# A projection pair ahead of the norm's factor, and four modulation groups on VectorE

## Chip, cores and metric

One NeuronCore of a Trainium2 chip runs the whole kernel. The time is the device time of one execution in microseconds (us); the runs timed give a median. The engines are TensorE (PE, with its weight loads as PEld), VectorE (DVE), ScalarE (ACT), GpSimd (POOL) and SyncE (SP, which here only issues transfers). A row of the profile names a line of the kernel as L and its number.

## What is computed

Two transformer blocks on a sequence of 256 tokens with 1024 channels, one batch. The change lies in the second block, at both places where a norm with a modulation stands ahead of projections:

```python
def rms_norm(x, g):
    xf = x.astype(jnp.float32)
    y = xf * lax.rsqrt(jnp.mean(xf * xf, axis=-1, keepdims=True) + RMS_EPS)
    return (y * g.astype(jnp.float32)).astype(x.dtype)

def modulate(h, shift, scale):
    return h * (1 + scale[:, None, :]) + shift[:, None, :]
...
        mod = jax.nn.silu(c) @ w_ada[l] + b_ada[l]
        sh1, sc1, g1, sh2, sc2, g2 = jnp.split(mod, 6, axis=-1)
        h = modulate(rms_norm(x, norm1_g[l]), sh1, sc1)
        x = x + g1[:, None, :] * token_mixer(h, w_in[l], rel_bias, ret_gn_g[l], ret_gn_b[l],
                                             w_ret_out[l], w_att_out[l], w_o[l])
        h = modulate(rms_norm(x, norm2_g[l]), sh2, sc2)
        x = x + g2[:, None, :] * squared_relu_mlp(h, w_ff1[l], w_ff2[l])
```

`token_mixer` projects h to retention queries, keys and values, to queries, keys and values of three groups of dilated attention, and to gates; `squared_relu_mlp` is max(h·w1, 0) squared, times w2.

## The kernel before

Activations lie with channels on the 128 partitions: x is `xT`, 8 tiles (k = 0 to 7) of 128 channels by 256 tokens. Weights come in units of 128 x 2048 float32, for a 256-wide projection 8 k-tiles of 256 columns. Each unit of the later stages is split into two parts: ScalarE copies it rounded into one of a few slots `w_hi` (L1319), GpSimd subtracts that from the raw unit in four quarters into `w_lo` (L615), and TensorE takes three products for each k-tile and each half of the columns: high by high, low by high, high by low (L701, L703, L704, in a pair L737). A unit of 256 columns is 48 such matmuls of 256 columns each. The input of a projection is split the same way: `parts[:, 0]` and `parts[:, 1]`.

Every engine runs its own list in program order; they meet at semaphores. SP issues the weight loads in the order of the list `LOADS`, each behind a wait for its slot. GpSimd walks the list `SPLIT`. ScalarE converts further units whenever `passing(name)` is called. Results of projections go through three PSUM banks `pp`, in rotation.

**A norm** between two projections (called x2 ahead of block 2, x3 ahead of its MLP) runs over all engines. Behind each of four output products (`wo1_0` to `wo1_3` for x2, `wo2_0` to `wo2_3` for x3) VectorE adds the product to x (L2048, L2188), ScalarE squares two k-tiles (L1371), VectorE folds them by one addition (`fold_squares`, L2042), and TensorE sums over channels by matmuls against ones (`stream_sums`, L813). ScalarE takes the root, VectorE the reciprocal, TensorE spreads the factor of each token over 128 rows (`stream_spread`, L821); VectorE multiplies x by gain and factor (L1721), ScalarE adds the shift and rounds to the high part (L1381), VectorE makes the low part (L1707). Only then can the next projection start; at both places it is a pair of units, which runs over all high parts first (`project_two`: rq0 and rq1, or f1_0 and f1_1). To have work meanwhile TensorE computes **modulation groups** there (`ada`, L1032): the modulation is a product of silu(c) with a 1024 x 6144 matrix in 12 groups of 512 columns, ad0 to ad11, each of two units. ad8 and ad9 stand at x2, ad10 and ad11 at x3. Groups 4 to 7 are computed on VectorE (`summed_rows`, L2126 and L2132: each of 8 k-tiles times its silu column, added in PSUM), and TensorE sums their rows over partitions by 32 matmuls of two columns (`summed_columns`, group modD, L1209). Small products modB and modC fold the other groups into columns (L1039).

After x2 come 4 units rq, 4 units rk, 8 units rv (as `rv0a`, `rv0b` and so on), then four retention heads; in head h TensorE computes scores (L1228), two fills of projections from `RET_FILL`, the mixing (L1241) and transposes. Then follow dilated attention with the gates between, the output projections `wr`, `wa`, `wo2`, norm x3, and the MLP (f1, f2).

Of the kernel before, what the change touches and what calls it, by code (L numbers as in the profile page):

```python
# [55 lines left out]
RET_FILL = [x for g in range(AG) for x in ([f"aq{g}_{i}" for i in range(2)], [f"ak{g}_{i}" for i in range(2)])] + \  # L56
    [[f"av{g}"] for g in range(AG)]
# [12 lines left out]

BRANCHES = ["wr0"] + [f"wa{i}" for i in range(4)] + [f"wr{i}" for i in range(1, 4)]
# [23 lines left out]
def group_plan():  # L95
# [11 lines left out]
    out += own([f"wo1_{i}" for i in range(4)]) + [(n, parts_of(n)) for n in ("ad8", "ad9")]  # L107
    out += own(["rq0", "rq1"]) + [("modB", [])]
# [21 lines left out]
BANKED = [g for g in GROUPS if f"{g}:1" not in GROUP_AT]  # L130
# [24 lines left out]
SPLIT = [u for u in WEIGHTS if u in SPLIT_SOON or WEIGHT_AT[u] >= WEIGHT_AT["rq0"] and u[:2] != "ad"]  # L155
# [25 lines left out]
ADA_VECTOR = ("ad4a", "ad5a", "ad4b", "ad5b", "ad6a", "ad7a", "ad6b", "ad7b")  # L181
ALONE = {u: NRAW + 5 + i for i, u in enumerate(("ad9a", "ad9b", "ad10a", "ad10b", "ad11a", "ad11b") + ADA_VECTOR)}


def raw_slots_of(n, u):

    if u in ALONE:
        return [ALONE[u]]
    if n >= WEIGHT_AT["rq0"] and u in SPLIT_AT:
        return range(NRAW + sum(n >= WEIGHT_AT[start] for start in RAW_MORE))  # L190
    return EARLY if n >= WEIGHT_AT["wo1_0"] else [*range(NRAW), *EARLY]
# [15 lines left out]
def loads_after():  # L207
# [3 lines left out]
    for u in LOADS:  # L211
        before = RAW_BEFORE[WEIGHT_AT[u]]
        if before is not None:
            most = max(most, LAST_READ[WEIGHTS[before]])
        elif u in ADA_VECTOR:
# [2108 lines left out]
```

## Time and profile before

| | us |
|---|---|
| median of 3 timed runs | 930.09 |
| lowest and highest | 927.95 and 930.27 |
| the profiled execution | 938.95 |
| its span, first to last instruction | 937.2 |
| TensorE busy in it | 906.6 |
| GpSimd busy | 619.7 |
| ScalarE busy | 433.1 |
| VectorE busy | 387.1 |

The profiled execution is one run with the profiler on; the others carry no profile. Busy times are unions of an engine's instructions. A matmul of 256 columns has a duration of about 0.28 us, but the next one starts 0.117 us after it: what a matmul costs in a stream is the distance between starts. The granted clock is given as a share of 2.4 GHz.

### The profile page before, as it was taken

To read this page: it belongs to the slowest core of one execution; us is meant where nothing else is said; L and a number is where in the kernel's file an instruction comes from. 1 tells how busy PE (TensorE), PEld (TensorE's weight loads), DVE (VectorE), ACT (ScalarE), POOL (GpSimd) and SP (SyncE) were. 2 spreads that over 40 slices of the span, in tenths; PEclk is the share of its full clock that TensorE was granted. 3 is DMA by queue.
4 is the path that set the end of the run, shared out by engine and by line. 5 is a ranking of instruction groups with operands and counts; after the bars stand their busy time and mean duration, and the time that the engine had idled before them with its cause. 6 is when DMAs were issued, how large, how long until landed. Compare 5 with 4: busy or idle time off the path is not lost.

```text
span 937.2 us, 16644 instructions
## 1 busy us (share of the span) xinstructions
PE 906.6 (97%) x6970; PEld 840.1 (90%) x6970; DVE 387.1 (41%) x782; ACT 433.1 (46%) x622; POOL 619.7 (66%) x485
## 2 busy tenths in 40 slices
PE   6999999999999999999999999999999899999997
PEld 5898888997778799889998899999999799999997
DVE  3998654205884476801110223131145544541001
ACT  2435654445656233443444447775334455543330
POOL 0756467740003369895777777768889589999880
PEclk9999999999999999999999999999999899999999
DMA  9854559761321778843444444445547455554421
GB/s 349 321 175 141 193 208 342 233 244 47 135 91 56 295 309 298 319 176 135 141 175 146 169 139 177 139 176 181 180 179 316 180 180 180 180 181 180 180 90 45
DMA packets 27906, 177.60 MB, mean 190 GB/s; under 512 B 3081, under 2 KB 5781, under 8 KB 7481
## 3 DMA queue, kind: packets, MB, share of 16 engines
q1 hardware_dynamic: 26248, 174.35, 50.9%
q10 hardware_dynamic: 1584, 2.20, 0.7%
q8 instruction: 55, 0.90, 0.4%
q14 instruction: 19, 0.15, 0.0%
HBM read 174.95 MB, written 3.43 MB: 190 GB/s over the span
## 4 chain that ended last, share of the span: by engine, by line
PE 90%; DVE 4%; ACT 2%; issue 1%; DMA 1%; POOL 1%; ACTq 0%; DVEq 0%; SPq 0%
PE proj L701 18%; PE proj L703 18%; PE proj L704 18%; PE proj L676 5%; PE proj L737 5%; PE proj L785 3%; PE proj L784 3%; PE proj L782 3%; PE proj L977 3%; PE proj L1032 1%; PE mixed L929 1%; DVE wide L2042 1%; PE proj L1052 1%; PE sums L813 1%; PE transposed L900 1%
## 5 line engine op out<-in xcount | busy, mean ns | idle before, releaser
L615 POOL TENSOR_TENSOR w_lo<-raw,w_hi 128x512 fp32r<-128x512 f32 (+2 forms) x336 | 429.1, 1315 | 232.8 <-ACT w_hi L1319 232.7
L703 PE MATMUL proj<-parts,w_lo 128*128 128x256 f32 x952 | 268.0, 282 | 0.6 <-POOL w_lo L615 0.6
L701 PE MATMUL proj<-parts,w_hi 128*128 128x256 f32 x904 | 258.1, 285 | 0.9 <-POOL w_lo L615 0.4
L704 PE MATMUL proj<-parts,w_hi 128*128 128x256 f32 x904 | 253.1, 280 | 0.0
L1319 ACT ACTIVATE w_hi<-raw 128x2048 fp32r<-128x2048 f32 (+2 forms) x84 | 158.9, 1893 | 114.8 <-DMA raw<-in_weights 56.6
L703 PEld LDWEIGHTS proj<-parts,w_lo 128*128 128x128 f32 x952 | 180.9, 190 | 1.7 <-POOL w_lo L615 0.8
L701 PEld LDWEIGHTS proj<-parts,w_hi 128*128 128x128 f32 x904 | 170.6, 189 | 3.2 <-issue 2.1
L704 PEld LDWEIGHTS proj<-parts,w_hi 128*128 128x128 f32 x904 | 170.9, 189 | 0.0
L615 POOL TENSOR_TENSOR w_lo<-arena,w_hi 128x512 fp32r<-128x512 f32 x36 | 48.8, 1393 | 43.3 <-ACT w_hi L1319 43.3
L1371 ACT ACTIVATE wide<-xT 128x512 f32<-128x512 f32 (+1 forms) x24 | 13.1, 555 | 93.5 <-DVE xT L2188 69.6
L737 PE MATMUL proj<-parts,w_hi 128*128 128x256 f32 x288 | 52.4, 281 | 0.7 <-DVE parts L1937 0.3
L1331 ACT ACTIVATE arena<-proj 128x512 f32<-128x512 f32 x34 | 20.2, 597 | 70.8 <-PE proj L704 52.0
L737 PEld LDWEIGHTS proj<-parts,w_hi 128*128 128x128 f32 x288 | 44.5, 188 | 3.6 <-issue 3.6
L701 PE MATMUL proj<-hid_hi,w_hi 128*128 128x256 f32 x160 | 45.3, 283 | 0.0
L782 PE MATMUL proj<-w_hi,parts 128*128 128x512 f32 x112 | 45.0, 402 | 0.0
L703 PE MATMUL proj<-hid_hi,w_lo 128*128 128x256 f32 x160 | 45.0, 281 | 0.0
L704 PE MATMUL proj<-hid_lo,w_hi 128*128 128x256 f32 x160 | 44.9, 281 | 0.0
L2188 DVE SCALAR_TENSOR_TENSOR xT<-proj,mod,xT 128x256 f32<-128x256 f32 x16 | 7.4, 480 | 90.5 <-PE proj L704 84.1
L785 PE MATMUL proj<-w_hi,parts 128*128 128x512 f32 x112 | 44.3, 396 | 0.0
L784 PE MATMUL proj<-w_lo,parts 128*128 128x512 f32 x112 | 44.3, 395 | 0.0
L615 POOL TENSOR_TENSOR w_lo<-raw,w_hi_a 128x512 fp32r<-128x512 f32 x28 | 37.7, 1382 | 7.9 <-ACT w_hi_a L1319 7.9
L2204 DVE TENSOR_TENSOR tmp<-tmp 128x512 f32<-128x512 f32 x16 | 17.8, 1110 | 44.3 <-ACT hid_hi L1653 44.3
(327 smaller groups left out, 2023.1 us busy)
## 6 DMA issues: line engine op xcount, KB each, us to landing
raw<-in_weights SPq DMA_DIRECT2D x104, 1024.0 KB, 5.0
arena<-in_weights SPq DMA_DIRECT2D x44, 1024.0 KB, 6.8
probT<-in_weights SPq DMA_DIRECT2D x8, 1024.0 KB, 6.0
dil_lines<-dil_line SPq DMA_DIRECT2D x1, 2304.0 KB, 13.3
raw<-in_weights SPq DMA_DIRECT2D x3, 512.0 KB, 6.1
dil_bias<-dil_lines SPq DMA_DIRECT2D x1, 1536.0 KB, 11.1
xT<-in_x SPq DMA_DIRECT2D x2, 512.0 KB, 5.8
arena<-in_alibi SPq DMA_DIRECT2D x1, 1024.0 KB, 20.0
```

The lines of the kernel that those rows point to most:

```text
L615: nc.gpsimd.tensor_tensor(lo_slots[RAW_AT[n]][:, at], raw_slots[RAW_AT[n]][:, at], hi_slots[HI_AT[m]][:, at].bitcast(F32), ALU.subtract).t ...
L676: last = nc.tensor.matmul(b[:, S * j:S * j + S], w[:, k, P * j:P * j + P], src[:, k, :], start=first, stop=done and (k == ks[-1] if not wa ...
L701: nc.tensor.matmul(dst, whi, h, start=first, stop=False)
L703: nc.tensor.matmul(dst, wlo, h, start=False, stop=False)
L704: last = nc.tensor.matmul(dst, whi, lo[:, k, :], start=False, stop=stop)
L737: last = nc.tensor.matmul(pair["banks"][i][:, S * j:S * j + S], w[low][:, k, P * j:P * j + P], parts[:, part, k, :], start=fresh, stop=fin ...
L782: nc.tensor.matmul(banks[t], parts[:, 0, kk, at], whi[:, k, :], start=kk == 0, stop=False)
L784: nc.tensor.matmul(banks[t], parts[:, 0, kk, at], wlo[:, k, :], start=False, stop=False)
L785: last = nc.tensor.matmul(banks[t], parts[:, 1, kk, at], whi[:, k, :], start=False, stop=kk == KD - 1)
L977: last = nc.tensor.matmul(dst, w[:, k, c:c + P], src[:, k, :], start=k == 0, stop=k == KD - 1)
L1319: nc.scalar.activation(hi_slots[HI_AT[m]][:, 0:kt * w], raw_slots[RAW_AT[n]][:, 0:kt * w], ACT.Copy) \
L1331: nc.scalar.activation(dst, b[:], fn, scale=scale).then_inc(free_of(name), 1)
```

## The change

At both norms a pair of units no longer waits for the norm. The pair multiplies x scaled by its channel gain alone, which needs no factor of the tokens. ScalarE writes the rounded product `x_gain` (high part) behind each pair of squares, VectorE the low part (`gained_low`). Two more columns carry the shift of the modulation, so each matmul of the pair has 258 columns. The result goes to the PSUM banks of the scores and the mixing (`pair_bank`), and on eviction VectorE multiplies it by the factor of each token (`pair_out`), and ScalarE adds the shift column as a bias. VectorE now sums all squares itself, so TensorE sums over one tile in place of four. The pair at x2 is ak2_0 and ak2_1 (keys of the third dilated group, which stood in the third retention head before), at x3 f1_0 and f1_1. `ada` no longer stands at the norms: groups 8 to 11 go to VectorE, in halves between the steps of the retention heads (`late_half`), all loaded into the tile `wide`, one after the other, and rows are summed over partitions by a transpose and a reduction on VectorE. One small product modD in the last retention head takes the place of modB, modD and modC.

```diff
-RET_FILL = [x for g in range(AG) for x in ([f"aq{g}_{i}" for i in range(2)], [f"ak{g}_{i}" for i in range(2)])] + \
-    [[f"av{g}"] for g in range(AG)]
+RET_FILL = [x.split() for x in ("aq0_0 aq0_1", "ak0_0 ak0_1", "aq1_0 aq1_1", "ak1_0", "ak1_1", "aq2_0 aq2_1", "av0", "av1", "av2")]
+BEFORE_NORM = dict(x2=("ak2_0", "ak2_1"), x3=("f1_0", "f1_1"))
+XW, XSTEP = S + 2, S + 16
...
+LATE_BEFORE = ("rv3b", "ak0_1", "aq1_1", "ak1_1", "aq2_0", "av0b", "av1a", "av1b")
...
+                if u in ADA_LATE:
+
+                    if u == ADA_LATE[0]:
+                        sp.wait_ge(sem("ada_used"), 5)
+                    else:
+                        sp.wait_ge(sem("late_used"), 2 * ADA_LATE.index(u))
...
+            def gained_products(name, i, ks):
+
+
+                u, parts_at = BEFORE_NORM[name][i], x_gain[name]
+                whi, wlo = weight(u)
+                for k in ks:
+                    if i == 0:
+                        pe.wait_ge(sem("gain_parts"), gain_parts_of(name, k))
+                    for j in range(2):
+                        dst, c = pair_bank(i, j)[:, 0:XW], slice(P * j, P * j + P)
+                        hi, lo = parts_at[:, 0, k, 0:XW], parts_at[:, 1, k, 0:XW]
+                        nc.tensor.matmul(dst, whi[:, k, c], hi, start=k == 0, stop=False)
+                        second_half(u, k)
+                        nc.tensor.matmul(dst, wlo[:, k, c], hi, start=False, stop=False)
+                        last = nc.tensor.matmul(dst, whi[:, k, c], lo, start=False, stop=k == KD - 1)
...
+                gained_products(name, 0, range(6))
+                pe.wait_ge(norm_done, n)
+                pe.wait_ge(sem("sq_total"), list(BEFORE_NORM).index(name) + 1)
+                column_sums(0, True, False)
+                column_sums(1, False, True).then_inc(norm_sum, 1)
+                state["norm"] += 1
+                gained_products(name, 0, range(6, KD))
+                stream_spread(name)
+                gained_products(name, 1, range(KD))
...
-            output(1, "x2", product, ("ad8", "ad9"))
-
-
-            project_two(("rq0", "rq1"), 2)
-            pe.wait_ge(sem("ada_cols"), ADA_GROUPS - 6)
-            mod_columns("modB", fold, ada_cols, ADA_VEC, ADA_TWO)
-            for name in [f"rq{i}" for i in range(2, 4)] + [f"rk{i}" for i in range(4)]:
-                project(name)
+            for i in range(4):
+                product(i)
+            around_norm("x2", "d")
+            for name in [f"rq{i}" for i in range(4)] + [f"rk{i}" for i in range(4)]:
+                project(name, 2 if name == "rq0" else None)
...
-            summed_columns("modD", ada_sums)
...
+            def gained_low(name, gain, i):
+
+
+                dve.wait_ge(stream_sq, squares_of(name, 2 * i))
+                if i:
+                    own.settle()
+                    ins = V.tensor_tensor(wide[:, 0:512], wide[:, 0:512], wide[:, 512 * i:512 * i + 512], ALU.add)
...
+                for k in (2 * i, 2 * i + 1):
+                    dve.wait_ge(sem("gain_high"), gain_parts_of(name, k))
+                    V.scalar_tensor_tensor(x_gain[name][:, 1, k, 0:S], xT[:, k, :], gain[:, k:k + 1], x_gain[name][:, 0, k, 0:S].bitcast(F32),
+                                           ALU.mult, ALU.subtract).then_inc(sem("gain_parts"), 1)
...
+                for j in range(2):
+                    own.did(V.tensor_copy(pair_shift(i, j), pair_bank(i, j)[:, S:S + 1]))
+                    V.tensor_tensor(dst[:, S * j:S * j + S], pair_bank(i, j)[:, 0:S], rstd[:, 0:S], ALU.mult).then_inc(sem("pair_scaled"), 1)
...
+            shift_low("x2", 0)
+            residual(1, lambda i: gained_low("x2", gain1, i - 1) if i else None)
+            gained_low("x2", gain1, 3)
+            stream_norm("x2", gain1[:], shift=0, pair=lambda i: akT[:, 2, 512 * i:512 * i + 512])
...
+                V.transpose(flip, rows[:]).then_inc(flipped, 1)
+                dve.wait_ge(flipped, g - (3 if g < 8 else 7))
+                at = 16 * (g - ADA_ONE // 4)
+                V.tensor_reduce(late_table[:, at:at + 16], cut(flip, HROW), AX.X, ALU.add).then_inc(sem("late_table"), 1)
...
+                late_half(2 * h + 1)
...
+                if h < RH - 1:
+                    late_half(2 * h + 2)
```

In the order of instructions TensorE's list at x2 shows it first. Before, from the last output product (32 matmuls from `arena` into `proj`) to the first matmul of the pair rq0, rq1:

```order
L676 MATMUL proj<-arena 128x256 x16
L813 MATMUL sums<-cols,wide 128x2 x2
L1032 MATMUL proj<-arena 32x512 x8
L813 MATMUL sums<-cols,wide 128x2 x6
L1032 MATMUL proj<-arena 32x512 x4
L821 MATMUL sums<-cols,rstd 128x128 x2
L1032 MATMUL proj<-arena 32x512 x4
L737 MATMUL proj<-parts,w_hi 128x256
```

Now, where the sums stand (L1141, L1143 and L1144 are the three products of the pair; 36 such matmuls of k-tiles 0 to 5 stand ahead, 12 of k-tiles 6 and 7 behind, then the spread):

```order
L1141 MATMUL scores<-x_gain_two,w_hi 128x258
L1143 MATMUL scores<-x_gain_two,w_lo 128x258
L1144 MATMUL scores<-x_gain_two,w_hi 128x258
L839 MATMUL sums<-cols,wide 128x2 x4
L1141 MATMUL scores<-x_gain_two,w_hi 128x258
```

The four modulation halves are gone from between, and the sums have moved behind 36 matmuls of the pair.

VectorE's list at x3, before, from the first residual addition to the low parts:

```order
L2188 SCALAR_TENSOR_TENSOR xT<-proj,mod,xT 128x256 x2
L2042 TENSOR_TENSOR wide<-wide 128x256
L2188 SCALAR_TENSOR_TENSOR xT<-proj,mod,xT 128x256 x2
L2042 TENSOR_TENSOR wide<-wide 128x256
L2188 SCALAR_TENSOR_TENSOR xT<-proj,mod,xT 128x256 x2
L2042 TENSOR_TENSOR wide<-wide 128x256
L2188 SCALAR_TENSOR_TENSOR xT<-proj,mod,xT 128x256 x2
L1842 STREAM_TRANSPOSE wide<-proj 128x512
L1844 COPY rstd<-wide 128x16
L1711 RECIPROCAL rstd<-rstd 128x4
L1721 SCALAR_TENSOR_TENSOR wide<-xT,gain,sums 128x256 x8
L1707 SCALAR_TENSOR_TENSOR parts<-wide,mod,parts 128x256 x8
```

Now (L2331 is the residual addition, L2140 the sum of squares, L2147 the low part of the scaled x):

```order
L2331 SCALAR_TENSOR_TENSOR xT<-proj,mod,xT 128x256 x4
L2147 SCALAR_TENSOR_TENSOR x_gain_three<-xT,gain,x_gain_three 128x256 x2
L2331 SCALAR_TENSOR_TENSOR xT<-proj,mod,xT 128x256 x2
L2140 TENSOR_TENSOR wide<-wide 128x512
L2147 SCALAR_TENSOR_TENSOR x_gain_three<-xT,gain,x_gain_three 128x256 x2
L2331 SCALAR_TENSOR_TENSOR xT<-proj,mod,xT 128x256 x2
L2140 TENSOR_TENSOR wide<-wide 128x512
L2147 SCALAR_TENSOR_TENSOR x_gain_three<-xT,gain,x_gain_three 128x256 x2
L2140 TENSOR_TENSOR wide<-wide 128x512
L2147 SCALAR_TENSOR_TENSOR x_gain_three<-xT,gain,x_gain_three 128x256 x2
L1781 RECIPROCAL rstd<-rstd 128x4
L1791 SCALAR_TENSOR_TENSOR wide<-xT,gain,sums 128x256 x8
```

Three folds of 256 columns became three sums of 512 columns, and eight low parts came in; six instructions now stand behind the last residual addition and ahead of the reciprocal.

## Rows read from the trace of the kernel before

**Rows 1.** The page: busy time of each engine.
```profile
PE 906.6 (97%) x6970; PEld 840.1 (90%) x6970; DVE 387.1 (41%) x782; ACT 433.1 (46%) x622; POOL 619.7 (66%) x485
```

**Rows 2.** Timeline of TensorE at x2: start, us, instruction, count [idle before].
```profile
316.38 0.50 PE L813 MATMUL sums<-cols,wide 128*128 128x2 f32 x4
316.81 1.92 PE L1032 MATMUL proj<-arena 128*32 128x512 f32 x16
...
321.09 0.71 PE L821 MATMUL sums<-cols,rstd 128*128 128x128 f32 x4
321.73 1.07 PE L1032 MATMUL proj<-arena 128*32 128x512 f32 x8
323.01 0.36 PE L737 MATMUL proj<-parts,w_hi 128*128 128x256 f32 x1 [0.21 <-ACT parts L1381]
...
334.29 0.30 PE L1039 MATMUL proj<-arena 128*128 128x32 f32 x2
334.86 0.38 PE L701 MATMUL proj<-parts,w_hi 128*128 128x256 f32 x1 [0.27 <-DVE arena L2106]
```

**Rows 3.** Timeline of TensorE at modD and the first retention scores.
```profile
413.67 3.63 PE L1209 MATMUL proj<-cols,wide 128*128 128x2 f32 x32
417.16 1.86 PE L1228 MATMUL scores<-arena 128*128 128x256 f32 x8
418.67 0.56 PE L701 MATMUL proj<-parts,w_hi 128*128 128x256 f32 x1
...
421.76 0.28 PE L704 MATMUL proj<-parts,w_hi 128*128 128x256 f32 x1
```

**Rows 4.** Stretch of time: us, busy of five engines (x instructions), TensorE's granted clock, DMA.
```profile
418.67:420.50 1.83, 1.83 (x10) 1.83 (x10) 0.56 (x1) 0.00 (x0) 1.83 (x3) 0.50 0.00 0
```

**Rows 5.** Timeline of TensorE at x3.
```profile
729.76 1.01 PE L813 MATMUL sums<-cols,wide 128*128 128x2 f32 x4 [5.57 <-DVE wide L2042]
730.64 0.56 PE L701 MATMUL proj<-parts,w_hi_a 128*128 128x256 f32 x1
...
735.69 0.29 PE L704 MATMUL proj<-parts,w_hi_a 128*128 128x256 f32 x1
...
738.67 0.51 PE L813 MATMUL sums<-cols,wide 128*128 128x2 f32 x4
...
745.30 0.36 PE L737 MATMUL proj<-parts,w_hi_b 128*128 128x256 f32 x1 [0.21 <-ACT parts L1381]
```

**Rows 6.** Timeline of VectorE: residual addition, rotation, merging, splitting and folding, low parts.
```profile
316.58 0.69 DVE L2048 TENSOR_TENSOR xT<-proj,xT 128x512 f32<-128x512 f32 x1 [5.28 <-PE proj L676]
...
334.04 0.42 DVE L2105 TENSOR_TENSOR arena<-tmp 128x256 f32<-128x256 f32 x1
...
337.40 1.52 DVE L2106 TENSOR_TENSOR arena<-tmp 128x256 f32<-128x256 f32 x1
...
698.51 5.17 DVE L1937 TENSOR_TENSOR parts<-arena,parts 128x512 fp32r<-128x512 f32 x3
...
718.81 10.90 DVE L2042 TENSOR_TENSOR wide<-wide 128x256 f32<-128x256 f32 x1 [0.70 <-ACT wide L1371]
...
747.27 3.25 DVE L1707 SCALAR_TENSOR_TENSOR parts<-wide,mod,parts 128x256 fp32r<-128x256 f32 x8
```

**Rows 7.** Timeline of GpSimd at x3.
```profile
724.49 4.94 POOL L615 TENSOR_TENSOR w_lo_a<-probT,w_hi 128x512 fp32r<-128x512 f32 x4
733.04 10.15 POOL L615 TENSOR_TENSOR w_lo<-raw,w_hi 128x512 fp32r<-128x512 f32 x8 [3.61 <-ACT w_hi L1319]
```

**Rows 8.** Groups by line and form: count, busy us, mean ns, idle before.
```profile
L782 PE MATMUL proj<-w_hi,parts 128*128 128x512 f32 x112 | 45.0, 402 | 0.0
L701 PE MATMUL proj<-parts,w_hi 128*128 128x256 f32 x904 | 258.1, 285 | 0.9 <-POOL w_lo L615 0.4 <-DVE arena L2106 0.3 <-ACT arena L1344 0.2
...
L764 PE MATMUL proj<-w_hi,parts 128*128 128x152 f32 x16 | 4.4, 277 | 0.0
```

**Rows 9.** Timeline of VectorE in the modulation groups 4 and 5.
```profile
373.81 7.99 DVE L2132 SCALAR_TENSOR_TENSOR scores<-arena,sq,scores 128x512 f32<-128x512 f32 x12
```

More of the change, by code:

```diff
@@ L106, in group_plan @@
     out += [(n, parts_of(n)) for n in fills_of(FILL_CD)]
-    out += own([f"wo1_{i}" for i in range(4)]) + [(n, parts_of(n)) for n in ("ad8", "ad9")]
-    out += own(["rq0", "rq1"]) + [("modB", [])]
+    out += own([f"wo1_{i}" for i in range(4)])
+    out += own(BEFORE_NORM["x2"]) + own(["rq0", "rq1"])
     rows = lambda n: [(n, [f"{n}a"]), (f"{n}:0", [f"{n}b"]), (f"{n}:1", [f"{n}b"])]
@@ L129 @@
 LAST_READ = {u: max(i for i, (_, us) in enumerate(PLAN) if u in us) for u in WEIGHTS}
-BANKED = [g for g in GROUPS if f"{g}:1" not in GROUP_AT]
+BANKED = [g for g in GROUPS if f"{g}:1" not in GROUP_AT and g not in BEFORE_NORM["x2"] + BEFORE_NORM["x3"]]
 FILL_AT = {n: i for i, n in enumerate(BANKED)}
@@ L188, in raw_slots_of @@
         return [ALONE[u]]
-    if n >= WEIGHT_AT["rq0"] and u in SPLIT_AT:
+    if n >= WEIGHT_AT["ak2_0"] and u in SPLIT_AT:
         return range(NRAW + sum(n >= WEIGHT_AT[start] for start in RAW_MORE))
@@ L212, in loads_after @@
         before = RAW_BEFORE[WEIGHT_AT[u]]
-        if before is not None:
+        if u in ADA_LATE:
+            most = max(most, GROUP_AT[LATE_AFTER[ADA_LATE.index(u)]])
+        elif u in ADA_VECTOR:
+            at = ADA_VECTOR.index(u)
+            most = max(most, GROUP_AT["wo1_3" if at < 4 else "rq0" if at == 4 else "rk3"])
+        elif before is not None:
             most = max(most, LAST_READ[WEIGHTS[before]])
-        elif u in ADA_VECTOR:
-            most = max(most, GROUP_AT["ad9" if ADA_VECTOR.index(u) < 5 else "rk3"])
-        elif u in ALONE:
-            most = max(most, GROUP_AT["wr3" if u[2] == "1" else "wo1_0"])
         elif u in RAW_MORE:
@@ L1252, in _ @@
                     end(last)
-            for n in "qk":
-                for i in range(2):
-                    pe.wait_ge(*evacuated(f"a{n}2_{i}"))
+            for i in range(2):
+                pe.wait_ge(*evacuated(f"aq2_{i}"))
+            pe.wait_ge(sem("pair_shifted"), 4)
             scores(PART["a"][0])
@@ L1534, in output_squares @@
                     stream_squares(2 * i, 2 * i + 2, f"wo{layer}_{i}")
+                    for k in (2 * i, 2 * i + 1) if gain is not None else ():
+                        nc.scalar.activation(hi[:, k, 0:S], xT[:, k, :], ACT.Copy, scale=gain[:, k:k + 1]).then_inc(sem("gain_high"), 1)
                 if layer == 0:
@@ L1598, in _ @@
                 passing(name)
+                if name == "rq0":
+                    for i in range(2):
+                        for j in range(2):
+                            act.wait_ge(sem("pair_scaled"), 2 * i + j + 1)
+                            k_out = akT[:, 2, 512 * i + S * j:512 * i + S * j + S]
+                            nc.scalar.activation(k_out, k_out, ACT.Identity, bias=pair_shift(i, j)).then_inc(sem("pair_shifted"), 1)
             for i in range(RH):
@@ L1694, in inverse, with stream_norm @@
                 own.settle()
-            def stream_norm(name, gain, shift=None):
+            def stream_norm(name, gain, shift=None, pair=None):
                 n = STREAM[name]
@@ L1723, in stream_norm @@
                     low(k)
+                if pair is not None:
+                    own.did(V.tensor_copy(rstd[:, 0:S], spread))
+                    own.settle()
+                    for i in range(2):
+                        pair_out(name, i, pair(i))
                 V.tensor_copy(bn[:, 0, 9:10], stream_rstd[:, 0:1]).then_inc(norm_done, 1)
@@ L2042, in fold_squares, with residual @@
                     V.tensor_tensor(a, a, b, ALU.add).then_inc(sem("sq_folded"), 1)
-            def residual(layer):
+            def residual(layer, after):
                 for i in range(4):
```

233 lines of the change are left out of this document (148 added, 85 removed).

## The prediction

> **What bounds the kernel now.** I read the page's busy times first: TensorE works 906.6 of 937.2 us, no other engine more than 619.7 [rows 1]. So work on another engine counts only where TensorE waits for it, and work taken from TensorE counts almost in full. The price of a matmul is the distance between two starts, not its duration: from 735.69 to 738.67, 25 matmuls of 256 columns start, one each 0.119 us [rows 5]; a unit of 48 takes 5.7 us. (A comparison of these kernels can tell about 0.3% from no change, here 2.8 us.) Second I read the timelines of TensorE at the three places that the change touches: x2 [rows 2], modD [rows 3, 4] and x3 [rows 5], and there VectorE and GpSimd [rows 6, 7].
>
> The profiled execution took 938.95, the median 930.09: 8.86 more. One stall explains this: at x3 TensorE stood idle 5.57 us for a fold on VectorE [rows 5], and that fold, 256 columns, took 10.90 us, from 718.81 to 729.71 [rows 6]. It ended just after four splits of GpSimd, 724.49 to 729.43 [rows 7]; GpSimd had worked before these too. After the wait the four column sums took 0.88 instead of 0.43, and 23 matmuls took 5.05 us (730.64 to 735.69) instead of 2.7: 5.57 + 0.45 + 2.3 = 8.3, with some small gaps before it 8.7. The timed runs reach from 927.95 to 930.27, so I take it that they don't hold this stall. My sum starts at 938.95 and takes it out, which gives 930.25.
>
> **At x2.** Before, from the end of `wo1_3` (316.38) to the first matmul of the pair (323.01) TensorE does 6.63 us of sums, modulation and spread [rows 2]. A set of four sums costs 0.43 (316.81 - 316.38); I count one more of these, ahead of `wo1_3`, that goes too. modB, 334.29 to 334.86, goes: 0.57. Together 7.63. What comes back: the sums, priced as two sets at 0.43 (there are four matmuls in all, so this is rather too much), and the spread, 321.73 less 321.09 = 0.64: 1.5. The pair has as many matmuls as before, of 258 columns in place of 256, about 1 ns more each. **Net -6.1.**
>
> Does TensorE wait anew there? From the end of `wo1_3`, VectorE adds the product (0.69), sums squares (0.69 by the same form, since GpSimd has nothing to do there), writes the low parts of k = 4 and 5 (0.42 each by the quiet row of 256 columns at 334.04 [rows 6]), sums again, and writes those of k = 6 and 7. k = 4 and 5 are there by 2.4; TensorE needs k = 4 after 24 matmuls, 2.8 us. k = 6 and 7 are there at about 4.1 and needed at 36 x 0.119 = 4.3 plus the sums, 5.1. The root and the reciprocal have 12 matmuls, then 48 of the second unit, before `pair_out` is needed. Behind the pair rq0 needs the parts of the norm, at 12.8 (the pair's 96 matmuls and 1.5). The spread ends at 7.15; before, from there to the first high part took 1.28 (321.73 to 323.01); with all eight products of VectorE (0.42 each) ahead of the first low part these are there at about 11. So nothing is late at quiet prices, but the margins are 0.4 to 2 us.
>
> **modD.** The 32 matmuls of two columns go: 413.67 to 417.16, 3.49 us [rows 3]. Behind them the clock falls: the granted clock from 418.67 is 0.50, that is 1.2 GHz [rows 4], and 14 starts take 3.09 us instead of 1.65 [rows 3]: another 1.4. What TensorE did before the fall were these matmuls of two columns and eight of scores. The new modD is a small product in the form of modB (0.30 [rows 2]); I take 0.4. **Net -4.5**; with no clock back it would be -3.1.
>
> The sums by which it goes move to VectorE: eight groups' flips, and for groups 8 to 11 eight halves of eight instructions of 256 columns. The same instruction with 512 costs 7.99/12 = 0.67 us for groups 4 and 5 [rows 9], the price of a quiet instruction of this size (0.69 [rows 6]), so with its sums in PSUM it pays nothing to GpSimd. A half of eight at 0.42 takes 3.4 us, with a flip about 5; VectorE is busy 387 of 937 us, so I cost them at **nothing**. The cover: SP's waits for `late_used` stand in its queue ahead of the weight loads that follow; I estimate, from when slots came free before, that each half is done some 2 us or more before the next unit's slot is free anyway. If a half took 1.5 for each instruction, 12 us, this cover would be gone, and the weights behind it, then TensorE, would be late by some 10 us.
>
> **At x3.** The same removal: 738.67 to 745.30, 6.63 [rows 5], one set of sums 0.43, modC 0.30 (the form of modB), less 1.5: **-5.9**. But here GpSimd splits weights without pause: 4.94 us for four, 10.15 for eight, 1.25 each [rows 7]. And VectorE's instructions are dearer beside it where both inputs lie in SBUF: 1.52 us for 256 columns beside GpSimd at 337.40, 0.42 for the same form when it is quiet at 334.04; three of 512 columns take 5.17, 1.72 each [rows 6]. From the last residual additions on there stand a sum, two low parts, a sum and two low parts. From the end of `wo2_3` I count: two additions 1.1, a sum 1.7, two low parts 3.0, again 1.7 and 3.0: the last low part at 10.5, the spread ended at 11.8, where a quiet course has 7.15. TensorE would wait for this: **+4.6**. The bound below is 0 (GpSimd happens to stand still, as in its 3.61 us of idle time at 733.04 [rows 7]), the one above is the row at 718.81, where one VectorE instruction of this kind lost to eight of GpSimd, +8.7 with the clock.
>
> In the Trainium skill, "SBUF — State Buffer", section "Who interferes with whom", speaks against this part: a VectorE instruction with two SBUF inputs contends with a GpSimd instruction that reads SBUF, and whoever starts first keeps the shared pair for its whole instruction. The row of 1.52 against 0.42 agrees: the wait, 1.1, is within one GpSimd instruction of 1.25. By the rule no instruction waits longer than that, and the sum would end at 918; by the row of 10.90, which the rule leaves unexplained, it can end much later.
>
> **The sum.** 938.95 - 8.7 - 6.1 - 4.5 - 5.9 + 4.6 = 918.35; I say **918**.
>
> **Rivals.**
> B, the port costs nothing on the path at x3: 918.35 - 4.6 = **913.7**. For it: the low parts of the norm itself take 3.25 for eight, 0.41 each, at 747.27 [rows 6], so beside idle stretches of GpSimd the price is the quiet one. Against it: GpSimd has weights f1_0 to f1_3 to split there, and that is what it did at 733 [rows 7].
> C, a VectorE instruction at x3 loses several turns in a row as at 718.81, or TensorE's clock falls in the wait, as it did after 5.57 us of idle time: 2.3 for the clock, up to 8.7 for both; **920.7 to 927**. For it: six such instructions stand where one stood ahead of the end. Against it: the timed runs seem free of the one that is there now.
> D, the late halves hold the loads. If each instruction costs 1.5 in place of 0.42, SP passes `late_used` some 10 us late, TensorE waits in the heads: 918.35 + 10 or so, **928 to 932**. Against it: 0.67 beside GpSimd [rows 9], since only the weights lie in SBUF, the sums in PSUM.
> E, ends slower: 258 columns cost like 512. 128 x 152 takes 277 ns where 256 takes 285 [rows 8], so the price isn't simply proportional; if it goes by steps of 256, each of the 192 matmuls of the two pairs costs up to 402 - 285 = 117 ns more: 22.5 us, **941**. It decides from 62 ns a matmul on (11.9/192), where all of the gain is gone. Against it: 117 ns for 256 columns more are 0.46 a column, and 0.119 us for 256 are 0.46 too, so columns are paid and not steps.
>
> **How the numbers follow.** Forecast A 0.48, 914 to 921; B 0.17; C 0.18; D 0.10; E 0.07. A, B and C together hold 0.83; the range from 911 (B, and 2.7 for cover that I priced too high at x2 and x3) to 927 (C's end) is theirs. Faster by over 0.3% is below 927.3: A, B, C and a part of D, 0.87; within 0.3%, 927.3 to 932.9: the rest of D, 0.06; slower: E, 0.07.
>
> **What the changed profile would show.** At x2 the first matmul of the pair right behind `wo1_3`, no idle time over 0.3 before k = 4 or k = 6, 0.118 us between starts of 258 columns, and the sums and the spread as the only small matmuls. Near the first retention scores: no 32 matmuls of two columns, granted clock 1.00. At x3 TensorE idle ahead of a matmul of the pair, with VectorE's `x_gain_three` as what ended it, 4 to 5 us in all; the low parts 1.5 and the sums 1.7 us each against 0.4 and 0.7 at x2; 17.4 us from the end of `wo2_3` to the first matmul behind the pair, 12.8 in B. The halves on VectorE at 0.4 an instruction, and no wait of TensorE in the heads that a late weight ends; if one is there, D is right. The forecast is wrong if TensorE's idle time at x3 is below 1 or above 7, or if matmuls of 258 columns start more than 0.13 us apart.

## The result and the profile after

The median of 20 runs is 926.89 us, against 930.83 for 20 runs of the kernel before; the ratio is 0.9947, with a 95% interval from 0.9931 to 0.9964. That is 3.9 us faster by the medians and 4.9 by the ratio, where 12 were forecast: inside the range, with the right sign, and less than half of the move. The profiled execution took 926.6, its span is 924.8. One of the six runs of e16 below took 2272.62 us, far from all others, and is left out of its numbers.

The page gives the busy times, and the shares of the chain that ended last (the chain before was 90% TensorE, 4% VectorE and 1% GpSimd):

```profile
PE 891.4 (96%) x6848; PEld 830.7 (90%) x6848; DVE 450.3 (49%) x885; ACT 440.8 (48%) x644; POOL 624.7 (68%) x485
...
PE 77%; POOL 10%; DVE 6%; ACT 3%; DMA 2%; issue 1%; ACTq 0%; DVEq 0%; SPq 0%
```

TensorE has 15.2 us less to do than in [rows 1]. So the work went as planned; but GpSimd is now in the chain with 10%. Where, the timelines tell. First x2, TensorE, the answer to [rows 2] (start, us, instruction, count):

```profile
313.58 0.47 PE L1141 MATMUL scores<-x_gain_two,w_hi 128*128 128x258 f32 x1
...
318.11 0.95 PE L839 MATMUL sums<-cols,wide 128*128 128x2 f32 x8
...
320.45 0.61 PE L847 MATMUL sums<-cols,rstd 128*128 128x128 f32 x4
```

The pair starts right behind `wo1_3`, with no wait in it. Now VectorE at both norms, the answer to [rows 6]: its sums (L2140) and low parts (L2147), at x2 and at x3:

```profile
314.57 0.68 DVE L2140 TENSOR_TENSOR wide<-wide 128x512 f32<-128x512 f32 x1
315.17 0.87 DVE L2147 SCALAR_TENSOR_TENSOR x_gain_two<-xT,gain,x_gain_two 128x256 fp32r<-128x256 f32 x2
...
719.02 2.94 DVE L2147 SCALAR_TENSOR_TENSOR x_gain_three<-xT,gain,x_gain_three 128x256 fp32r<-128x256 f32 x2
721.89 1.76 DVE L2140 TENSOR_TENSOR wide<-wide 128x512 f32<-128x512 f32 x1
723.57 2.90 DVE L2147 SCALAR_TENSOR_TENSOR x_gain_three<-xT,gain,x_gain_three 128x256 fp32r<-128x256 f32 x2
```

0.43 and 0.68 us at x2, 1.47 and 1.76 at x3, beside GpSimd. TensorE at x3, the answer to [rows 5], from the first matmul of the pair to the first of f1_2:

```profile
717.29 0.28 PE L1141 MATMUL scores<-x_gain_three,w_hi_b 128*128 128x258 f32 x1
...
723.79 1.02 PE L839 MATMUL sums<-cols,wide 128*128 128x2 f32 x8 [0.78 <-DVE wide L2140]
725.20 0.36 PE L1141 MATMUL scores<-x_gain_three,w_hi_b 128*128 128x258 f32 x1 [0.38 <-DVE x_gain_three L2147]
...
735.13 0.29 PE L727 MATMUL proj<-parts,w_hi 128*128 128x256 f32 x1
```

17.84 us, where the forecast has 17.4. Up to here TensorE is 21.5 us ahead of the profiled execution before (735.13 against 756.66; the sum has 20.6), and this was the end of my sum. Then two waits follow, at the start of f2_0 and behind f2_2:

```profile
814.16 0.28 PE L730 MATMUL proj<-parts,w_hi_b 128*128 128x256 f32 x1
816.59 0.36 PE L727 MATMUL proj<-hid_hi,w_hi 128*128 128x256 f32 x1 [2.15 <-POOL w_lo L641]
...
855.01 1.01 PE L839 MATMUL sums<-cols,wide 128*128 128x2 f32 x4 [3.85 <-DVE wide L2118]
855.88 0.56 PE L727 MATMUL proj<-hid_hi,w_hi 128*128 128x256 f32 x1
856.25 0.41 PE L729 MATMUL proj<-hid_hi,w_lo 128*128 128x256 f32 x1
```

By the ends of the products the first costs 2.4 us (f1_15 to f2_0 takes 13.89 where it takes 11.51 without a wait), the second 6.4 (f2_2 to f2_3 18.35 in place of 11.96; the matmuls behind it start 0.21 us apart for 3.5 us, the granted clock there is 0.50). What VectorE and GpSimd did meanwhile:

```profile
840.76 14.20 DVE L2118 TENSOR_TENSOR wide<-wide 128x256 f32<-128x256 f32 x1 [0.49 <-ACT wide L1420]
```

```profile
734.42 6.07 POOL L641 TENSOR_TENSOR w_lo<-raw,w_hi_a 128x512 fp32r<-128x512 f32 x4 [4.34 <-ACT w_hi_a L1368]
...
807.94 11.81 POOL L641 TENSOR_TENSOR w_lo<-raw,w_hi 128x512 fp32r<-128x512 f32 x8
...
849.69 4.99 POOL L641 TENSOR_TENSOR w_lo_b<-arena,w_hi_a 128x512 fp32r<-128x512 f32 x4
858.08 5.00 POOL L641 TENSOR_TENSOR w_lo_a<-probT,w_hi_b 128x512 fp32r<-128x512 f32 x4 [3.40 <-ACT w_hi_b L1368]
```

From 734.42 to 854.7 GpSimd splits 84 quarters without an idle moment. The eight from 807.94 on are f2_0a and f2_0b. TensorE waits for the sixth, since it waits for the first half of the second unit at the start of the product. The fold of the last norm (xf, `fold_squares`) was issued at 840.76 and ended at 854.96, when GpSimd's run was over. The sixth quarter by itself, now:

```profile
815.08 1.26 POOL L641 TENSOR_TENSOR w_lo<-raw,w_hi 128x512 fp32r<-128x512 f32 x1
```

In the kernel before, the sixth quarter and the first matmul of f2_0 stand the other way round:

```profile
831.30 1.29 POOL L615 TENSOR_TENSOR w_lo<-raw,w_hi 128x512 fp32r<-128x512 f32 x1
```

```profile
836.10 0.28 PE L701 MATMUL proj<-hid_hi,w_hi 128*128 128x256 f32 x1
```

Before, the quarter is done at 832.6 and TensorE comes at 836.1: 3.5 us of slack. Now TensorE could start at 814.3, one distance behind 814.16, and the quarter is done at 816.3, 2.1 us too late.

### The profile page after: what moved, and what is told of

It reads as the page before. It is cut to its first block, busy times and chain, and to the rows that moved or that the text cites. A ratio compares the mean times of both kernels' runs of the same rounds, so it can differ in the third digit from the quotient of the medians.

```text
span 924.8 us, 16534 instructions
## 1 busy us (share of the span) xinstructions
PE 891.4 (96%) x6848; PEld 830.7 (90%) x6848; DVE 450.3 (49%) x885; ACT 440.8 (48%) x644; POOL 624.7 (68%) x485
## 4 chain that ended last, share of the span: by engine, by line
PE 77%; POOL 10%; DVE 6%; ACT 3%; DMA 2%; issue 1%; ACTq 0%; DVEq 0%; SPq 0%
PE proj L727 15%; PE proj L729 15%; PE proj L730 15%; POOL w_lo L641 7%; PE proj L702 5%; PE proj L763 3%; PE proj L1003 2%; PE proj L810 2%; PE proj L811 2%; PE proj L808 2%; DMA raw<-in_weights 2%; DVE wide L2118 2%; POOL w_lo_b L641 1%; POOL w_lo_a L641 1%; PE mixed L955 1%
## 5 line engine op out<-in xcount | busy, mean ns | idle before, releaser
L727 PE MATMUL proj<-parts,w_hi 128*128 128x256 f32 x904 | 257.3, 285 | 1.1 <-POOL w_lo L641 0.9
L730 PE MATMUL proj<-parts,w_hi 128*128 128x256 f32 x904 | 252.5, 279 | 0.0
L727 PEld LDWEIGHTS proj<-parts,w_hi 128*128 128x128 f32 x904 | 169.9, 188 | 3.3 <-issue 2.6
L730 PEld LDWEIGHTS proj<-parts,w_hi 128*128 128x128 f32 x904 | 170.3, 188 | 0.0
L2331 DVE SCALAR_TENSOR_TENSOR xT<-proj,mod,xT 128x256 f32<-128x256 f32 x16 | 7.4, 481 | 87.1 <-PE proj L730 81.5
L2344 DVE TENSOR_TENSOR tmp<-tmp 128x512 f32<-128x512 f32 x16 | 21.0, 1310 | 33.3 <-ACT hid_hi L1723 33.3
L763 PE MATMUL proj<-parts,w_hi 128*128 128x256 f32 x192 | 35.1, 282 | 0.5 <-DVE parts L2013 0.3
L727 PEld LDWEIGHTS proj<-hid_hi,w_hi 128*128 128x128 f32 x160 | 31.1, 195 | 2.3 <-issue 2.3
```

The source lines that it names most:

```text
L727: nc.tensor.matmul(dst, whi, h, start=first, stop=False)
L730: last = nc.tensor.matmul(dst, whi, lo[:, k, :], start=False, stop=stop)
L763: last = nc.tensor.matmul(pair["banks"][i][:, S * j:S * j + S], w[low][:, k, P * j:P * j + P], parts[:, part, k, :], start=fresh, stop=fin ...
L2344: own.did(V.tensor_tensor(r, r, r, ALU.mult))
```

## Experiments

Theory T: what is missing is lost in the MLP, since TensorE's lead grew and GpSimd's did not. Rivals: R1, the long fold is an accident of one execution; R2 or R3, GpSimd (or the transfers) binds the MLP as a whole. C3 is the forecast's own term at x3. Ratios are to the kernel before, run beside each on the same chip, with their 95% interval; they need not be the quotient of the two medians.

### e5, e6: both kernels once more

> The kernel before once more, for a second profile. T (the stall at x3 stands in the profiled run alone): the fold at x3 that took 10.90 us takes at most 3, TensorE's idle time there is under 1 us, and the time is 928 to 932. Rival (the stall belongs to every run of the kernel before): again 9 to 12 us, 5 to 6 us of idle time, 937 to 940.

> The changed kernel once more. T (the fold behind f2_1 falls into GpSimd's run without a pause in every run): 12 to 15 us for it again, 3 to 5 us of idle time of TensorE behind f2_2, and 2 to 2.7 us ahead of f2_0; 925 to 929. Rival R1 (an accident): the fold takes under 3 us and the time is 919 to 922.

e5 took 928.66. Its fold at x3, and the granted clock where retention starts (stretch, us, busy of five engines, clock, DMA):

```profile
725.56 1.48 DVE L2042 TENSOR_TENSOR wide<-wide 128x256 f32<-128x256 f32 x1 [3.55 <-ACT wide L1371]
```

```profile
418.00:420.00 2.00, 2.00 (x20) 2.00 (x19) 0.00 (x0) 0.00 (x0) 2.00 (x3) 1.00 0.00 0
```

The stall at x3 belongs to the profiled execution before and not to every one, as forecast: it is not in e5, nor in the traces of e10 and e14, where this fold takes 0.45 and 1.36. Without it wo2_2 to f1_1 takes 25.43 us in place of 32.63, so it cost 7.2 and not 8.7. Of the 111 timed runs of the kernel before that are on record 15 lie above 936 us; whether they hold it no trace tells. The fall of the clock behind modD is not always there either.

e6 took 925.61. Its fold of xf took 2.28 us, so that stall is not in every run: R1 holds for this one. But the wait at f2_0 was longer, 3.44, and with the clock behind it f1_15 to f2_0 took 16.69, 5.2 us too much. The loss in the MLP is 5.2 in one execution and 8.8 (2.4 + 6.4) in the other; its form differs. That e6 is not 3.6 us faster for it comes from ahead of x2, where nothing was changed: e6 ends wo1_2 4.3 us later (311.31 against 307.02). In two stretches there its clock was 0.50, where the first profile has 1.00:

```profile
217.00:220.00 3.00, 3.00 (x13) 2.42 (x12) 2.20 (x8) 0.21 (x2) 0.00 (x0) 0.50 0.01 3
278.50:281.50 3.00, 3.00 (x32) 3.00 (x32) 2.51 (x7) 0.18 (x2) 0.00 (x0) 0.50 0.00 0
```

So what a place costs is read there, and not from the times of single executions.

### e1, e9, e13: the two losses one by one, and both

e1 lets TensorE sum all eight tiles of squares of xf, without the folds:

```diff
-                if i < 3:
+                every = i == 3 or name in ('xf',)
+                if not every:
                     pe.wait_ge(sem("sq_folded"), folds_before(name) + i + 1)
...
-                for k in (2 * i,) if i < 3 else (2 * i, 2 * i + 1):
-                    if i == 3:
+                for k in (2 * i, 2 * i + 1) if every else (2 * i,):
+                    if every:
                         pe.wait_ge(stream_sq, squares_of(name, k))
```

> The changed kernel, but TensorE sums all eight tiles of squares of the last norm (xf), so the three folds of VectorE are gone there; six column sums of two columns come in, 0.11 us each, 0.65 in all. Theory T (GpSimd splits without a pause from f1_4 on, and far beyond the end of f2_1, so that the fold behind f2_1 waits 14.20 us for a turn and TensorE loses 3.85 us to it and about 2.4 to the lower clock behind it): 926.9 - 6.4 + 0.65, 919.5 to 922. Rival R1 (the long fold is an accident of the profiled run): 924 to 927. Rival R2 (TensorE would wait for GpSimd's weights there anyway): 926 to 927.5.

e9 moves the wait for the second unit of an f2 product to its first use:

```diff
-                        whi, wlo = weight(u)
+                        whi, wlo = weight(u, name[:2] != "f2" or k0 == 0)
...
+                    if name[:2] == "f2" and k == 16:
+                        pe.wait_ge(lo_ready, 4 * SPLIT_AT[u] + 2)
```

> The changed kernel, but TensorE waits for the second weight unit of each f2 product where it first reads it, behind 48 matmuls (5.7 us), and not at the start of the product. T2 (the MLP's loss is the wait at f2_0 for the first half of f2_0b, 2.15 to 3.44 us and up to 1.9 for the clock behind it; it is there because GpSimd starts f1_4 behind the norm and the pair no longer lies between that and f1_2): no idle time ahead of f2_0, and f1_15 to f2_0 takes 11.4 us; 4 to 5 less than 926.9, so 921.5 to 923.5. Rival R3 (GpSimd binds as a whole, the wait only moves to a later place): 925 to 927.

e13 has both edits:

> The changed kernel with the late wait at f2 and the sums of xf on TensorE. T3 (the fold of xf ends with GpSimd's run at about 855 however early TensorE comes there, so that taking away the wait at f2_0 alone only lengthens that stall, 7.13 in place of 3.85 us, and taking away the fold alone leaves 2.7 to 3.4 us and the clock at f2_0): both together give 5 to 7 us, 919.5 to 922, the forecast. Rival R3 (GpSimd binds the MLP as a whole): 924 to 926, as the fold alone.

e15 is the changed kernel beside e13 on the same chip:

> The changed kernel itself, beside the others on the same chip: 925.5 to 928.5. T3 expects it 5 to 7 us above e13.

| | median us | ratio, interval |
|---|---|---|
| e15, the changed kernel | 927.24 | 0.9956, 0.9933 to 0.9979 |
| e1, no fold of xf | 924.60 | 0.9918, 0.9888 to 0.9947 |
| e9, late wait at f2 | 927.98 | 0.9969, 0.9943 to 0.9994 |
| e13, both | 920.47 | 0.9889, 0.9868 to 0.9910 |

e1 gave back some 2.5 us where I expected 5 to 7, and e9 nothing where I expected 4 to 5. The trace of e9 shows why. TensorE's waits (in all, times, longest), and VectorE's fold:

```profile
PE sums L842 <- DVE wide L2121: 7.1, 1, 7.1
```

```profile
838.01 17.48 DVE L2121 TENSOR_TENSOR wide<-wide 128x256 f32<-128x256 f32 x1 [0.49 <-ACT wide L1423]
```

The wait at f2_0 is gone (f1_15 to f2_0 takes 11.51), TensorE comes to xf 2.7 us earlier, and the fold waits 3.3 us longer: it ends with GpSimd's run, at 855.5, as it ended at 855.0 in the changed kernel. With the clock behind this wait f2_2 to f2_3 takes 22.29, 10.3 too much. In e1 in turn the wait at f2_0 stayed, 2.66 us and 1.7 for the clock. Its column sums are also dearer than the 0.65 I had put: f2_3, f2_5 and f2_7 take 0.45 us more each (12.41 for 11.96 at f2_3), 1.35 in all. In e15 the fold passed early, and the wait was in its long form; its waits, the fold, and the stretch behind the wait with its granted clock of 0.50:

```profile
PE proj L727 <- POOL w_lo L641: 4.0, 2, 3.4
```

```profile
847.18 2.43 DVE L2118 TENSOR_TENSOR wide<-wide 128x256 f32<-128x256 f32 x1 [0.48 <-ACT wide L1420]
```

```profile
821.66:824.70 3.04, 3.04 (x14) 3.04 (x15) 0.29 (x1) 0.00 (x0) 3.04 (x3) 0.50 0.26 108
```

With both edits TensorE has no wait of the MLP left among its longest; the four first of e13:

```profile
PE proj L1082 <- DMA raw<-in_weights: 7.4, 1, 7.4
PE transposed L930 <- DVE prob L1889: 2.6, 3, 1.6
PE scores L916 <- DVE prob L1847: 1.5, 2, 1.3
PE mixed L959 <- DVE arena L1905: 0.9, 2, 0.6
```

e13 is 6.8 us below e15, and at 0.9889 it has nearly the move that was forecast (918 to 930.09 is 0.987). So T holds, in the form that both losses must go: either alone leaves the other to eat all or most of the gain. R2 and R3 fall, since the work of GpSimd and the transfers are the same in e13.

### e2, e10, e14: the same edits on the kernel before

> The kernel before with the same edit. T2: it has no idle time at f2_0, so nothing changes: within 1.5 us of the kernel before. Rival (the edit helps for another reason): 3 us or more faster.

> The kernel before with the sums of xf on TensorE, x3 as it was. T3: there the fold of xf stands at the end of GpSimd's run and is hidden, so nothing is gained: from 1 us faster to 1.5 slower. Rival: 3 us or more faster.

e10: 930.40, ratio 0.9985 (0.9956 to 1.0014). e14: 931.55, 1.0017 (0.9999 to 1.0034). Neither edit helps the kernel before: the losses that they take away came with the change.

> The kernel before with the same edit at its norms x3 and xf: no folds on VectorE, twelve more column sums, 1.3 us. T: before, the fold of xf stands at the end of GpSimd's run (2.15 us, hidden), and the one at x3 stalls in some runs; 927.5 to 930, that is its lowest runs of 928 plus at most 1.3, a gain of 0 to 3 us. R1 (such stalls take the same from both kernels): as much gain as in the changed kernel.

e2 takes the folds of x3 too, and is slower, 1.0048 (1.0023 to 1.0073), 937.33, which no theory had. In its trace a copy of a modulation group at x3, of 16 columns, now meets GpSimd's run and ends with it, at 738.96; TensorE waits 3.47 us for the factor behind it:

```profile
733.70 5.26 DVE L1845 COPY rstd<-wide 128x16 f32<-128x16 f32 x1
```

In e5 this copy takes 0.45 us. So to take one waiting instruction out of VectorE's list can put another one at the wrong moment.

### e3, e4, e7: giving GpSimd its lead back

In both kernels ScalarE rounds the weights of f1_4 behind the high parts of norm x3, and GpSimd splits them then. Before, the pair (11.4 us) lay between the high parts and f1_2; now it lies ahead of the norm, and f1_2 follows the high parts at once. GpSimd starts f1_4 at 749.86 before, 6.8 us ahead of the first matmul of f1_2 at 756.66, and at 734.42 after, 0.7 us ahead of it at 735.13. The rows before:

```profile
749.86 3.10 POOL L615 TENSOR_TENSOR w_lo<-raw,w_hi_a 128x512 fp32r<-128x512 f32 x2 [6.67 <-ACT w_hi_a L1319]
```

```profile
756.66 0.28 PE L701 MATMUL proj<-parts,w_hi 128*128 128x256 f32 x1
```

That is where the lead goes; of these 6.1 us 5.6 are still missing at f2_0 (3.5 ahead before, 2.1 behind now). In e5, without the stall, the lead is 8.1 at f1_4 and the slack at f2_0 again 3.5.

e3 rounds f1_4 ahead of the root (`if stream == "x3": passing("f1_0")` in front of `root(stream)`); e7 also rounds f1_5 ahead of the evictions of the pair (`passing("f1_1")` for both of them), and has the sums of xf on TensorE; e4 cuts GpSimd's work on f1_4 instead, and so leaves out the low part of that unit.

> The changed kernel, but ScalarE rounds the weights of f1_4 ahead of the root of x3 (its slot is free from the end of wo2_3, 717.45, its raw unit from 711.77) and not behind the high parts. T: GpSimd's idle 4.34 us at 730 are gone and it reaches f2_0 and the end of its run about 4 us earlier, so the wait of 2.15 at f2_0 is gone and the fold of xf waits 4 us less (-2.4 and -3 to -5); but the eight low parts of the norm x3 then run beside GpSimd, 1.48 in place of 0.41 each, and TensorE waits 3 to 4 us for them ahead of f1_2: 922 to 927. If GpSimd is not what the MLP waits for: 927 to 931, the loss at f1_2 alone.

> The changed kernel with the sums of xf on TensorE, and ScalarE rounds f1_4 ahead of the root of x3 and f1_5 right behind the high parts, ahead of the two evictions of the pair. T (GpSimd's lead over TensorE in the MLP is what the change lost, since the weights of f1_4 and f1_5 stand behind the norm on ScalarE): GpSimd splits f1_5 by 742 and not 747, no wait at f2_0, no stall at xf: 926.9 - 2.5 - 6.4 + 0.65 = 918.6, from 917 to 921. Rival R2 (GpSimd's pace of about 6 us a unit against TensorE's 5.7 binds whatever its start): the wait at f2_0 stays at 2 us or more, 922 to 925 as with the sums alone.

> The changed kernel without the low part of the weights of f1_4: GpSimd's four instructions there are cut to 32 columns, about 4.5 us less, and TensorE multiplies the high part in its place, so its work is the same. This leaves out a part of the computation. T: the wait of 2.15 at f2_0 is gone, GpSimd's run ends near 850 and the fold of xf with it, before TensorE needs it at 851: 917.5 to 920.5. R1 and R2, or a bound by the transfers: 925 to 927.

e3: 925.85, 0.9933 (0.9904 to 0.9963). e7: 924.08, 0.9904 (0.9882 to 0.9926). e4: 926.21, 0.9943 (0.9917 to 0.9969). e3 lies where I expected it, but not for the reason I gave: the wait at f2_0 is still there, and f1_15 to f2_0 takes 17.22. e4 gained nearly nothing over the changed kernel, and e7 nearly nothing over e1. GpSimd's timeline, first of e3, then of e7, shows why:

```profile
730.22 5.45 POOL L641 TENSOR_TENSOR w_lo<-raw,w_hi_a 128x512 fp32r<-128x512 f32 x4
742.29 6.02 POOL L641 TENSOR_TENSOR w_lo<-raw,w_hi_b 128x512 fp32r<-128x512 f32 x4 [6.62 <-ACT w_hi_b L1368]
```

```profile
737.35 5.77 POOL L641 TENSOR_TENSOR w_lo<-raw,w_hi_b 128x512 fp32r<-128x512 f32 x4
749.75 6.42 POOL L641 TENSOR_TENSOR w_lo_b<-arena,w_hi 128x512 fp32r<-128x512 f32 x4 [6.62 <-ACT w_hi L1369]
```

The unit rounded early is split early, and then GpSimd waits 6.62 us for the next one, f1_5 in e3 and f1_6 in e7, which still stands behind the pair's evictions on ScalarE. In e4 it waits 3.61 us for f1_5 in the same way. In e7 the wait at f2_0 shrank to 0.81 us, but GpSimd now worked beside the low parts of norm x3 (1.2 us each), and f1_1 to f1_2 took 7.9 us in place of 5.6. So one unit moved does not help: in e3 and e4 the lead is lost again at the next unit, in e7 the gain is paid for at f1_2. That the lead is set by the order on ScalarE is shown by these waits.

### e8, e11: the term at x3

e8 leaves out the low parts of f1_2 and f1_3 on GpSimd:

```diff
-                    at = slice(kt * w // 4 * i, kt * w // 4 * (i + 1))
+                    at = slice(kt * w // 4 * i, kt * w // 4 * (i + 1) if u not in ('f1_2', 'f1_3') else kt * w // 4 * i + 32)
```

> The changed kernel without the low parts of the weights of f1_2 and f1_3 (GpSimd's eight instructions there are cut to 32 columns, and TensorE multiplies the high part in their place; this leaves out a part of the computation). Theory C3 (at x3 VectorE's sums and low parts pay 1 us each for GpSimd beside them, which TensorE waits for): from the end of wo2_3 to the first matmul of f1_2 it takes 13 to 13.8 us in place of 17.9, the low parts 0.42 and the sums 0.7; the time falls by 4 to 5, to 922 to 923. Rival (the wait at x3 comes from matmuls of 258 columns, the clock, or a chain over ScalarE): 17 us or more there and 926 to 928.

920.44, 0.9858 (0.9829 to 0.9886). From the end of wo2_3 to the end of f1_1 it takes 12.95 us, against 17.84 in the profiled execution of the changed kernel, 17.27 in e6 and 16.99 in e15. VectorE at x3 in e8:

```profile
721.70 0.87 DVE L2147 SCALAR_TENSOR_TENSOR x_gain_three<-xT,gain,x_gain_three 128x256 fp32r<-128x256 f32 x2
722.49 0.74 DVE L2140 TENSOR_TENSOR wide<-wide 128x512 f32<-128x512 f32 x1
```

The prices of x2, and 4.0 to 4.9 us less: C3 is right, and its size (4.6) too. A part of the 4.9 is the clock, 0.50 for 3.4 us at x3 in that profile and 1.00 in e8; e6, also at 1.00 there, gives 4.3. The fall of 6 to 7 us in the median is a little more than this; what the rest is, is not shown.

e11 lets TensorE sum the eight tiles of x3 (as e1 does for xf), e12 and e16 do this together with the edits of e13:

> The changed kernel, but at x3 TensorE sums all eight tiles of squares and VectorE adds none: 12 more column sums, 1.3 us, against three additions of VectorE, two of them 0.8 and 1.76 us on the path. C3 (the path at x3 goes over VectorE's instructions beside GpSimd): the low parts are there at 6.8 us behind wo2_3 in place of 9.1, the distance from the end of wo2_3 to the first matmul of f1_2 falls from 17.9 to about 14.2; 922.5 to 924.5. Rival (it goes over the low parts alone): 16.5 or more there and 925.5 to 928.

> The changed kernel with the late wait at f2, the sums of x3 on TensorE and the sums of xf on TensorE. If the three losses are what stood between the forecast and the result: 926.9 - 4.5 - 3.5 - 2 (the fold of xf stalled in two of three profiles, 6.4 each, so 2 to 4 on the mean) + 0.65: 916 to 919. If GpSimd binds as a whole (R3): 921 to 924.

> The three edits again (late wait at f2, sums of x3 and xf on TensorE), for more runs: 919 to 922, and up to 3 below e13 by the shorter path at x3; level with e13 if the lower clock behind the 16 column sums, seen in the last trace, is there in most runs.

e11: 928.43, 0.9964 (0.9938 to 0.9990), no faster, though from wo2_3 to f1_1 it takes 15.8 us in its profile, 1 to 2 less than in the changed kernel. Its profiled execution, in which the fold of xf took 2.42 us, is with 921.56 the fastest of its twelve; ten of them lie between 925.96 and 931.60. That the MLP takes back in most runs what is won at x3 would fit this, but no trace of the slower runs shows it. e12 and e16, where both losses of the MLP are gone, give 0.9886 (0.9855 to 0.9918) and 0.9880 (0.9857 to 0.9903), 920.83 and 919.23: 10 to 11 us below the kernel before, all of it computed; but they can't be told from e13. In their traces x3 is hardly shorter either: wo2_3 to f1_1 takes 18.82 in e12 and 17.28 in e16, against 18.34 in e13. In e12 the granted clock was 0.50 for 6.8 us there. The 16 column sums do not explain this, since e13, which has four, shows the same, and e11, which has 16, shows 1.00. The rows of e12, e13 and e11:

```profile
728.00:732.00 4.00, 4.00 (x20) 4.00 (x21) 0.18 (x1) 0.26 (x1) 3.18 (x3) 0.50 0.00 0
```

```profile
727.75:734.58 6.83, 6.79 (x32) 6.73 (x32) 4.31 (x9) 1.82 (x5) 5.74 (x5) 0.50 0.29 78
```

```profile
727.00:729.00 2.00, 2.00 (x19) 2.00 (x19) 0.36 (x2) 0.07 (x1) 2.00 (x3) 1.00 0.00 0
```

## Why the prediction was right and where it failed

**The stall in the profiled execution** was rightly left out (e5); it cost 7.2 us, not 8.7. The base, 930.25, is all the same only 0.6 below the median of 20.

**x2 and modD**, -10.6 in the sum. From the end of wo1_2 to that of av2, with all of both in it, the profiled execution before took 224.83 us, the one after 214.38: -10.45. But this holds for an execution with the fall of the clock behind modD. It is there in the profiled execution before, in e2 and in e14, and not in e5 and e10, where the stretch takes 222.9. Against these x2 and modD give 8 to 9, so the term was some 2 us too large. I had put the bound without the clock, and took the value with it.

**The late halves at nothing** was right. VectorE's group in the changed kernel:

```profile
L2268 DVE SCALAR_TENSOR_TENSOR sums<-wide,sq,sums 128x256 f32<-128x256 f32 x56 | 22.7, 485 | 5.4 <-DMA wide<-in_weights 5.4
```

22.7 us for 56, 0.41 each; no wait of TensorE in the heads stands in its list. Rivals D and E fall with this and with the matmuls of 258 columns, whose starts are 0.121 us apart.

**x3**, -5.9 + 4.6. The place, the cause and the size were right: 17.84 us where 17.4 stood, low parts 1.47, sums 1.76; e8 shows the cause. The form was not: I looked for 4 to 5 us of idle time, and there are 2.2 in five pieces (0.23, 0.43, 0.78, 0.38, 0.36), the rest being gaps too short for the view and the clock at 0.50, 1.2 GHz, for 3.4 us. In e6, at 1.00, the idle time is 3.1 in five pieces. Against an execution before without its stall (e5, wo2_2 to f1_1 25.43), the changed one is 1.9 us faster (23.52); the sum has 1.3.

**The sum** is the step that failed. It ended at x3, as "938.95 - 8.7 - 6.1 - 4.5 - 5.9 + 4.6", and so took all that follows as moved by the same amount. Up to the end of f1_1 this came out, 21.5 us where the sum has 20.6, though luck has a part in it: 2.2 of the 21.5 TensorE had already at the end of wo1_2 (309.19 before, 307.02 after), ahead of the change, and 1.9 are the clock behind modD, which not every execution has. Behind f1_1 5.2 to 8.8 us were lost again, which no term, no rival and no bound had; my two signs of being wrong looked at x3 and at the matmuls alone, and neither came. My working said that GpSimd splits without pause at x3, and looked only for what this does to VectorE there. Two rows of the trace before would have told it: the sixth quarter of f2_0's units at 832.6 against TensorE at 836.1, 3.5 us of slack, and GpSimd's start on f1_4, which stands behind the high parts on ScalarE, 6.8 us ahead of f1_2. A change that puts the pair ahead of the norm takes 6 of these 6.8 us from GpSimd's lead, and that is more than the slack. Without both losses e13 stands at 920.47; without the 1.35 us of its added column sums that would be 919.1, an estimate from the ends of the products, against the 918 of the sum.

**Rival C** named the mechanism, an instruction of VectorE that loses turn after turn, and placed it at x3, where none did (the longest of the new ones took 1.76); its other half, the fall of the clock, came at x3 in the profiled execution (0.50 from 727.0 to 730.5). That 926.89 lies inside its 920.7 to 927 is luck. The long turn came at xf: there the fold lost 12 turns (GpSimd instructions that ended while it waited) in the profiled execution and in e4, and 14 in e9, and passed within 2.7 us in e3, e6, e8, e11 and e15. In the first three TensorE had lost 0 to 2.4 us at f2_0, in the other five 5.1 to 5.7: one loss or the other was there in all eight. In the kernel before that fold stands at the end of GpSimd's run and takes 2.15 us, hidden.

What stays open: why such an instruction passes in one execution at the second end of a GpSimd instruction and in another at none until GpSimd pauses, and whether the loss at f2_0 has to do with it. No run here tells what decides it.

## What to carry to other kernels

When an engine that bounds the kernel gains time in one place, follow the work of the engine that feeds it through to the end: write down, before the change, how far ahead it is at each place where it is waited for, and what stands ahead of its first step in the order of the others. A sum that ends at the last edit holds only if all these leads are larger than what the change takes from them. Two waits for the same run of one engine hide each other, so an experiment that takes away one of them and gains nothing has not cleared it: take away both.

## What the runs showed of the hardware

An instruction of VectorE with both inputs in SBUF, of 256 columns and 0.43 us by itself, took 10.90, 14.20 and 17.48 us beside a GpSimd that worked without a pause, and each time ended with GpSimd's run. A copy of 16 columns took 5.26. The Trainium skill, "SBUF — State Buffer", section "Who interferes with whom", says that the one which starts first keeps the shared pair for its whole instruction; the low parts at x3 (1.47, one GpSimd instruction of 1.3 us in the way) agree, and the waits over 8 to 14 GpSimd instructions in a row are longer than the forecast took from that rule. The measurement decides: beside such a GpSimd the wait can last until its next pause, as it did at xf in three of eight executions.

The granted clock of TensorE fell to 0.50 behind waits of 3.4 to 7 us, and behind 2.66 us in e1, but not behind the 2.15 in the changed kernel. It also fell in stretches without a long wait, and there only in some executions of the same instructions: at modD in three of five of the kernel before and its variants, at x3 in the first profile of the changed kernel and in e15 and not in e6, and ahead of x2 in e6 at two places where the first profile has 1.00. The price was 1.4 to 2.5 us in most places, and 3.2 in e9, where the matmuls behind the wait of 7.1 took this much longer.
